# A state-space mixer in three written-out tiles instead of four looped ones, with the next tile's operands made inside the current tile

**Profile.** The page is one execution under the profiler, slowest core; times in us unless marked ns, Lnnn a source line. Parts: engine busy times, 40 slices in busy tenths (PEclk is TensorE's granted clock), DMA queues, the critical chain, the costliest instruction groups (busy, mean ns, idle before and its releaser), DMA issues.

```text
span 1754.4 us, 28598 instructions
## 1 busy us (share of the span) xinstructions
PE 1504.4 (86%) x11093; PEld 1352.1 (77%) x11093; DVE 1034.0 (59%) x1341; ACT 649.9 (37%) x733; POOL 168.6 (10%) x119
## 2 busy tenths in 40 slices
PE   3796559859696977789999989999699999999993
PEld 2795335428595866479999979899499999999993
DVE  3555554263434535455544655757588888788785
ACT  2102222222120211134433222533466776677761
POOL 1101003300000000010005420315100000000000
PEclk9898779867685767889999989999699999999996
DMA  8344689920202021224444343335278888888881
GB/s 345 105 158 165 222 306 329 379 96 1 97 0 96 1 96 62 108 76 157 151 162 165 116 179 121 120 112 182 99 279 324 298 304 305 318 301 300 315 299 64
DMA packets 48526, 320.88 MB, mean 183 GB/s; under 512 B 6016, under 2 KB 6160, under 8 KB 19344
## 3 DMA queue, kind: packets, MB, share of 16 engines
q1 hardware_dynamic: 41328, 292.53, 45.8%
q0 software_dynamic: 7136, 27.47, 4.4%
HBM read 315.59 MB, written 4.39 MB: 182 GB/s over the span
## 4 chain that ended last, share of the span: by engine, by line
PE 69%; DVE 11%; issue 9%; ACT 4%; DVEq 2%; DMA 2%; POOL 1%; ACTq 0%; SPq 0%; POOLq 0%
PE ps L320 31%; PE ps L1425 8%; PE ps L2244 4%; PE ps L2246 4%; PE ps L2245 4%; PE ps L340 2%; PE ps L2195 2%; PE ps L458 2%; ACT wexp L309 1%; PE ps L758 1%; PE ps L1415 1%; PE ps L949 1%; DVE hT L2377 1%; PE ps L386 1%; PE ps L2218 1%
## 5 line engine op out<-in xcount | busy, mean ns | idle before, releaser
L2164 DVE TENSOR_TENSOR wexp<-ring,wexp 128x2816 fp32r<-128x2816 f32 x98 | 302.9, 3091 | 65.5 <-ACT wexp L309 65.3
L320 PE MATMUL ps<-hx_hi,wsplit 128*128 128x320 f32 x1120 | 252.0, 314 | 22.8 <-DVE hx_lo L437 18.3
L309 ACT ACTIVATE wexp<-ring 128x2816 fp32r<-128x2816 f32 x98 | 250.8, 2560 | 27.3 <-PE ps L2246 27.2
L320 PEld LDWEIGHTS ps<-hx_hi,wsplit 128*128 128x128 f32 x1120 | 191.4, 192 | 23.6 <-issue 23.6
L320 PE MATMUL ps<-hx_lo,wsplit 128*128 128x320 f32 x560 | 175.5, 313 | 0.0
L2244 PE MATMUL ps<-wexp,xg_hi 128*128 128x352 f32 x512 | 168.4, 329 | 2.7 <-DVE xg_lo L2382 2.7
L2246 PE MATMUL ps<-wexp,xg_lo 128*128 128x352 f32 x512 | 165.3, 323 | 0.0
L2245 PE MATMUL ps<-wexp,xg_hi 128*128 128x352 f32 x512 | 165.0, 322 | 0.0
L1425 PE MATMUL ps<-arena 128*128 128x128 f32 (+1 forms) x960 | 142.4, 324 | 9.6 <-ACT arena L1382 8.9
L1425 PEld LDWEIGHTS ps<-arena 128*128 128x128 f32 (+1 forms) x960 | 138.0, 235 | 14.8 <-ACT arena L1382 10.5
L299 DVE TENSOR_TENSOR wsplit<-ring,wsplit 128x2048 fp32r<-128x2048 f32 (+1 forms) x49 | 115.2, 2352 | 30.7 <-ACT wsplit L309 30.1
(11 more groups left out here) (387 smaller groups left out, 2710.5 us busy)
## 6 DMA issues: line engine op xcount, KB each, us to landing
ring<-in_exp_w SPq DMA_DIRECT2D x100, 1408.0 KB, 7.5
ring<-in_w_mod SPq DMA_DIRECT2D x48, 1024.0 KB, 7.9
ring<-in_ffn_gu SPq DMA_DIRECT2D x22, 1024.0 KB, 4.8
arena<-in_cache_v POOLq DMA_DIRECT2D x64, 256.0 KB, 5.7
arena<-in_cache_k SPq DMA_DIRECT2D x64, 256.0 KB, 5.9
ring<-in_w_in_o SPq DMA_DIRECT2D x16, 1024.0 KB, 4.9
ring<-in_w_in_e SPq DMA_DIRECT2D x13, 1024.0 KB, 4.8
ring<-in_ffn_down SPq DMA_DIRECT2D x8, 1408.0 KB, 5.9
```

The costliest lines, as they stand in the source:

```text
L309: return nc.scalar.activation(out, in_, ACT.Copy)
L320: mm = nc.tensor.matmul(out, u, v, start=first and p == 0, stop=last and p == 2)
L2164: eng.tensor_tensor(lo, ring[:, expert_slot(j), :], hi.bitcast(F32), ALU.subtract).then_inc(lo_exp, 1)
```

**Old kernel.**

| | us |
|---|---|
| median of three runs | 1756.62 (1755.41 to 1758.41) |
| profiled execution | 1756.74 |
| its span | 1754.4 |
| TensorE busy | 1504.4 (86% of the span) |
| VectorE busy | 1034.0 (59%) |
| ScalarE busy | 649.9 (37%) |

**Computes.**

```
def _rwkv7_scan(r, w, k, v, kk, a, s0):
    '''S_t = S_{t-1} (diag(w_t) - kk_t (kk_t*a_t)^T) + v_t k_t^T ;  y_t = S_t r_t.'''
    def step(s, inp):
        r_t, w_t, k_t, v_t, kk_t, a_t = inp
        sa = jnp.einsum('nhvk,nhk->nhv', s, kk_t)
        s = (s * w_t[:, :, None, :] - sa[..., None] * (kk_t * a_t)[:, :, None, :]
             + v_t[..., None] * k_t[:, :, None, :])
        return s, jnp.einsum('nhvk,nhk->nhv', s, r_t)
```

**Patch.** There are three tiles, written out one after the other without loops (TILES). The third holds all eight sample sequences, 8 tokens in 16 slots each, in eight chunks. Two sequences share a block of 32 partitions; so B and K are copied twice, once with the odd and once with the even blocks of 16 set to zero (ScalarE, `evenodd`), and a chunk's product reads the whole block of 32. The masks for 32 slots become masks for 16; one of them and `evenodd` come by a new load (`rwkv_masks`, 66 KB) ahead of the load of the states. A sample tile has no ET mask.

The next tile's operands are made inside the current tile: ScalarE's exponentials after s4 (`exps_scalar`), VectorE's products in three portions (`scaled_vector`), and TensorE's turn ahead of the last chunk step (`turn_tensor`). Their places in SBUF are the matrices MT and RW and a set of chunk ends for each tile. For tile 1 they are in the preparation, and so is modulation unit 8; three units are left, one after each tile.

Step s1 alternates the lower and the upper head (`beside`), the banks' steps are now "s1a" (two banks of each head) and "s1b". The 64-row product and MT times V move behind the squares of both heads. TensorE doesn't wait for the output addition ahead of the modulation unit, but ahead of s1 of the next tile.

```
+    TILES = ((0, 0), (0, 1), (1, 0))
+    MOD_AFTER = (7, 8, 9)
...
+    def exps_scalar(t):
+        col, stg, comp, n = tile_views(t)
+        for dst, src, s_ in ((ex1, cum, -KAPPA), (ex2, cum, KAPPA), (ex3, cumprev, -KAPPA)):
+            last = nc.scalar.activation(comp(dst), col(src), ACT.Exp, scale=s_)
+        last.then_inc(r_exps, 1)
...
+        if TILES[t][0]:
+            nc.vector.memset(st[:, rows[0]:rows[-1] + 1, :], 0.0)
...
+        dve.wait_ge(r_pe, P_.at("s1a"))
         for h in range(2):
             m, b = mats[h], 4 * h
...
+            masked(m["A0"], b, cst["low16"])
+            last = masked(m["A1"], b + 1, cst["up16"])
+            if part == 0:
+                last = masked(m["ET"], b + 1, cst["up32off"])
+            last.then_inc(r_dve, 1)
...
+            if t + 1 < len(TILES):
+                if s_ == "s4":
+                    scaled_vector(dve, t + 1, (stQ, stK))
+                if s_ == "s5":
+                    scaled_vector(dve, t + 1, (stB, stV))
...
+        if t + 1 < len(TILES):
+            dve.drain()
+            scaled_vector(dve, t + 1, (stR,))
...
+        copies("s2", (("A2", 0), ("A3", 1)))
+        copies("s3", (("A0", 0), ("A1", 1)))
+        if part == 0:
+            copies("s4", (("A2", 0),))
+        else:
+            for name, tok in (("ET", tokB), ("MT", tokK)):
+                for x in range(2):
+                    last = nc.scalar.activation(mats[x][name], tok, ACT.Identity,
+                                                scale=evenodd[:, x:x + 1])
+            last.then_inc(r_act, 1)
+        if t + 1 < len(TILES):
+            exps_scalar(t + 1)
...
+        def beside(b, l, r):
+            for k in range(4):
+                for h in range(2):
+                    last = mm_(ps[:, 4 * h + b, k * P:k * P + P], head(l, h, k), head(r, h, k),
+                               start=True, stop=True)
...
+        pe.wait_ge(r_act, A_.at("tok"))
+        if t:
+            pe.wait_ge(r_dve, rdve[t - 1].at("yt"))
+        pe.wait_ge(mod_ready, (MOD_AFTER[t - 1] if t else MOD_AFTER[0] - 1) + 4)
+        beside(0, stQ, stB)
+        beside(1, stB, stQ).then_inc(r_pe, 1)
...
+        for cc in range(2, C):
+            chunk_products(cc)
+            chunk_step(cc - 1)
+        if t + 1 < len(TILES):
+            turn_tensor(pe, t + 1)
+        chunk_step(C - 1)
...
+        for t, u in enumerate(MOD_AFTER):
+            rtile_tensor(pe, t)
+            mod_tensor(pe, G_MOD1, u, u + 2)
```

More of the change, by code:

```diff
@@ L1243, in program, with n_chunks, both, tile_steps @@
-    ract = [Steps(r_act, ACRS[x], x * 2 * len(ACRS[0])) for x in range(2)]
+        scaled_vector(dve, 0, (stQ, stK, stB, stV))
+        scaled_vector(dve, 0, (stR,))
+        mod_vector(dve, 8)
+    TILES = ((0, 0), (0, 1), (1, 0))
+    MOD_AFTER = (7, 8, 9)
+    def n_chunks(part):
+        return 2 * 4 if part else 4
+    def both(*names):
+        return [f"{x}{h}" for x in names for h in range(2)]
+    def tile_steps(part):
+        last = n_chunks(part) - 1
+        pe = ["s1a", "s1b", "s20", "s21", "s2x"]
+        pe += both("s3", "s4", "s6") if part else both("s3", "s4", "s5", "s6", "s7", "s8")
+        pe += ["yr", "wc0", "wc1", "y0"]
+        dve = ["m10", "m11", "mt", "g0", "qx"]
+        dve += both("g1", "g2", "zf") if part else both("g1", "g2", "g3", "zf")
+        dve += ["rw", "ac0", "ac1", "s0"]
+        for c in range(2, last + 1):
+            pe += [f"wc{c}", f"y{c - 1}"]
+            dve += [f"ac{c}", f"s{c - 1}"]
+        act = ["tok"] + both("sq2", "sq4")
+        act += ["masked"] + both("z") if part else both("sq8", "z", "ez")
+        act += ["y0"] + [f"bd{c}" for c in range(n_chunks(part) if part else 1)]
+        return pe + [f"y{last}"], dve + [f"s{last}", "yt"], act
@@ new lines, in rtile_vector @@
+            if part == 0:
+                last = masked(m["ET"], b + 1, cst["up32off"])
+            last.then_inc(r_dve, 1)
+        dve.wait_ge(r_pe, P_.at("s1b"))
+        for h in range(2):
+            masked(mats[h]["MT"], 4 * h + 2, cst["up16" if part else "up32"])
+        for h in range(2):
+            last = masked(mats[h]["NT"], 4 * h + 3, up16incl if part else cst["up32incl"])
+        last.then_inc(r_dve, 1)
+        dve.drain()
+        for h in range(2):
+            m = mats[h]
+            last = nc.vector.tensor_tensor(heads4(m["G"]), heads4(m["A1"]),
+                                           ident.unsqueeze(1).to_broadcast([P, 4, P]), ALU.add)
@@ L1297, in rtile_vector @@
+        last.then_inc(r_dve, 1)
+        dve.wait_ge(r_pe, P_.at("s2x"))
+        for h in range(2):
+            masked(mats[h]["QT"], 4 * h + 2, up16incl if part else cst["up32incl"])
+        for h in range(2):
+            last = nc.vector.tensor_copy(heads4(mats[h]["X"])[:, :, 0:64],
+                                         ps[:, 4 * h + 3, 0:256].rearrange("p (k v) -> p k v", v=64))
+        last.then_inc(r_dve, 1)
+        for s_, src in (("s3", 2), ("s4", 3), ("s5", 1))[:3 - part]:
             for h in range(2):
@@ L1343, in chunk_state @@
             dve.drain()
-            if part == 0 and cc < 3:
+            if part == 0 and cc < C - 1:
                 for q in (0, 64):
@@ L1615, in rwkv_scalar @@
         rwkv_prep_scalar(act)
-        for part in range(2):
-            with act.Fori(0, 2) as i:
-                rtile_scalar(act, part, i)
-                mod_scalar(act, G_MOD1, i + (6 + 2 * part), i + (8 + 2 * part))
+        for t, u in enumerate(MOD_AFTER):
+            rtile_scalar(act, t)
+            mod_scalar(act, G_MOD1, u, u + 2)
         rwkv_post_scalar(act)
```

307 lines of the change are left out of this document (152 added, 155 removed).

**Outcome.** Faster: a run takes 6.5% less time than it did.

The changed kernel takes 1642.99 us (median) against 1757.51: the ratio is 0.9347, 95% interval 0.9332 to 0.9362, so 114.5 us less. Forecast were 1647.7 us and 1637 to 1668. The profiled execution took 1639.58 us, of which 1637.7 are span. Its span is 116.7 us shorter than that of before (1754.4); 3.4 us of it are this execution's lead over the median. Of the four executions behind the median one took 1878.14 us at a mean clock of 0.71 instead of 0.91, a slow state that the ratio leaves out.

What follows compares the result with a forecast made beforehand. Bound by a chain through TensorE, VectorE and ScalarE, no one engine or transfer. Stretches 395.8 + 33.0 + 30.2 + 31.4 + 30.2 + 21.3 + 47.9 = 589.8 against 698.76, 109.0 less than 1756.74: 1647.7 us, range 1637 to 1668.

Steps and rivals of the forecast that it cites:

- A: Whole kernel: the forecast case itself, 1647.7 us, chance 0.62.
- Start of tile 1: Preparation ahead of tile 1, one modulation unit moved there: products start at 395.8 us against 397.64, 1.8 less.
- Products of a tile: Each tile's product stretch, shortened by alternated halves: 33.0, 31.4 and 21.3 us for the three tiles, 27.8 less.
- rival C: First step of each tile: halves run one after another, products keep old times, 27.8 us back, 1675.5; chance 0.06.
- The warning at the forecast's end: Forecast wrong above all if first step is unpaired, or clock falls in the 2.7 us wait and s6 to s8 run at half.
- G wait: Prompt tiles, ahead of s6: TensorE idles 2.7 us until VectorE's last additions to G.
- Boundary: Chunks and way to the next tile's products: 30.2 us instead of 42.47 and 41.97, two boundaries 24.0 less.
- next late is the modulation unit: What would be late after the change: the modulation unit at each boundary, and VectorE's masks at each tile's start.
- One sample tile: Eight chunks in one sample tile instead of two: 47.9 us after its products; fourth tile gone, 55.2 less.
- B: First step of each tile: halves overlap but clock stays at 0.50 into the squarings, 11 us more, 1658.7; chance 0.14.
- D: Work inserted for each next tile is exposed in full: 9.2 us more than forecast, 1656.9; chance 0.10.
- E: Three written-out tiles: TensorE's code is delivered too slowly, slower than before; 45 ns a record eats 109 us; chance 0.01.

**Why the prediction was right, and where it was not.**

The forecast, 1647.7, was 4.7 us above the median and A, the case it forecast, is the one that happened. The ledger's end was forecast at 589.8 and was 582.0 and 585.5.

**Start of tile 1.** The forecast put the products 11.5 us behind the first bias addition of unit 7 (384.33 to 395.8). They came 11.4 behind it, 382.00 to 393.40, with unit 8 in 5.16 us (5.3 in the forecast) at a mixed clock and the turn in 1.91 at full clock, as argued:

```profile
382.00 1.16 DVE L369 TENSOR_SCALAR modT<-ps,bmod 128x9 f32<-128x9 f32 x8
...
383.25 5.16 PE L347 MATMUL ps<-ring,cT 128*32 128x256 f32 x64 [3.75 <-issue]
...
389.27 1.91 PE L1494 MATMUL ps<-consts,arena 128*128 128x128 f32 x16
```

The 2.4 us that it came too early lie ahead of the changed part. In other executions with the same code ahead of it, tile 1 starts anywhere from 392.0 to 398.1, so these 2.4 us are within what one execution differs from another. The distance from the bias addition is 11.40 to 12.46 us in them, and was 13.31 before: this part of the change is worth 0.9 to 1.9 us, against 1.8 in the sum, and the other 2.3 of the ledger's 4.24 are scatter ahead of it.

**Products of a tile.** The sum of the three terms, 85.7, met 86.6 and 89.8. The steps, too: 3.84 us for the paired step against 3.6, the wait for QT and X that ends 13.36 us into the tile against 13.4, and TensorE's idle time ahead of s6 2.16 and 2.36 against 2.7. For tile 1 the forecast took a mixed clock; nine profiles of ten have it, and the profile that the ledger rests on is the tenth, so its 31.46 against 33.0 is luck of that execution. What failed is rival C's price. "Then the products keep their old times (VectorE hides behind them): 27.8 back" set the whole gain of the products down to the overlap. Undoing the pairs brought back 7.7 (1.2 us of it in the first step of tile 2 at full clock, some 1.7 a fall of the clock in the sample tile); undoing the order of the 64-row product and MT times V, 17.5, by the ledger more clock than wait; the early report, 4.5. The overlap without the rest gave nothing. The forecast's step by step times of TensorE and VectorE hold all of these edits and came out right; its rival took only one of them away and put the old times in for all. The warning at the forecast's end came true in tile 2: the clock fell behind the G wait. That is 1.57 of the 1.8 us between 31.4 and 33.23.

**Boundary.** Forecast 30.2, measured 27.78 and 28.18. The term mis-sized is the unit: 5.2 us from a row at half clock, 3.66 measured, since the clock has risen during the turn ahead of the last chunk step. The third unit, without a turn ahead, took 5.08. The same turn "costs 1.2" in the forecast. It took 2.94 in place of a wait of 2.35, and gave 0.8 back in the step behind it. That the clock of the stretch ahead decides the unit was argued for tile 1's start and not for the boundary. What is late now, again as forecast ("next late is the modulation unit"): the unit, then ScalarE's copy of it, and behind that the token copies. Timeline of ScalarE:

```profile
449.96 0.38 ACT L359 ACTIVATE modrow<-ps 128x256 f32<-128x256 f32 x1 [20.89 <-issue]
450.46 1.57 ACT L1443 ACTIVATE arena<-ps 128x512 f32<-128x512 f32 x3
451.91 0.68 ACT L1445 ACTIVATE arena<-ps 128x256 f32<-128x256 f32 x2
```

The turn was done at 445.1, but ScalarE's program has the unit's copy ahead of the token copies. VectorE's bias additions end at 452.07 anyway, so putting them first would give at most some 0.4 us a boundary. It wasn't tried.

**One sample tile.** The rest of it was forecast at 47.9 and took 46.03. The first step of the eight ran at full clock, and the steps are 4.58 us apart (546.00, 550.58, 555.16), against 4.61: the 16 columns of L1640 instead of 32 bring 0.03 a step. The masked copies on ScalarE, counted at 2.2, lay under other work.

**The rivals.** B (clock at half through the first step and into the squarings) did not come: in tile 2 the first step took 3.84 us in all ten of those profiles with alternated halves, and in the sample tile in all but two (5.27 and 5.21). In tile 1 nine of ten had the clock at half for part of the step (5.35 to 5.47). The row that spoke for B, 13.4 us at 0.50, belongs to the unpaired step: at its very place, behind the same turn and the same 2.22 us of idle time, the paired step had the clock up before it ended in all four tiles of the kernel before with pairs alone. D (inserted work exposed in full): refuted by the boundaries, shorter than forecast, and by G waits no longer than forecast. E (code delivered too slowly): the kernel before, written out, took the same time.

**What stays open.** The operands inside the tile and TensorE not waiting for the output addition were never undone one by one. The experiments that undo a part add up to 28.8 + 17.5 + 8.5 + 7.7 + 6.8 + 4.5 = 73.8 of 114.5 us. The sum is rough, since the parts are not independent (the moved 64-row products are paired products too), some of it is the clock's scatter, and 2.95 of the 28.8 is that kernel's own wait. The other 40.7 I ascribe to these two parts and to the overlaps of parts with each other, but that is only argued: before, TensorE idled 5.94 us ahead of the turn for the operands and 2.27 ahead of the unit for the addition at a boundary.

**What to carry to other kernels.**

In a chain through several engines, take stock of an edit by the order in which results are reported and waited for, not by the work that it shortens: a step that got 8 us shorter gave nothing in the kernel before, and moving two products back among the ones that the chain needs cost 17 in the fast one. A wait of TensorE that is removed can be worth more than its length, since the clock may fall behind it (2.36 us of wait and 1.57 of clock here, though the fall came behind 10 of 15 such waits, and one profile says little of it); so fill it with work that must be done anyway, as the turn does. And test a gain's parts by undoing them one at a time in the fast kernel, and one of them alone in the slow one: the two answers differ (7.7 us and nothing for the pairs).

**What the runs showed of the hardware.**

Products with 64 rows of weights on the two halves of the array start 6 to 7 ns apart when alternated, 112 ns a pair, and even in runs of eight they overlap where the halves change (36 records start in two us when alternated, 28 in runs of eight). The Trainium skill (TensorE: Matmul & The Clock Gate, Part 3) says that products on distinct row groups run concurrently, with some 4 ns between starts; these runs agree that they run concurrently, with 6 to 7 ns between starts.

That a step of TensorE has no gap doesn't settle its clock. In the kernel before, the first step of 64 records ran 13.4 us without a gap and at 0.50 from end to end, in each of four tiles; with the two halves alternated, at the same place, the clock rose inside the step in each of four. In the kernel with eight records of a half in a row it also came back inside the step (at 402.4 and 528.7). Why is not shown.

The same program can differ in it. The same 64 records took 3.84 us in one profile and 5.47 in the other, at the same place and with the same idle time of 2.22 us ahead of them. The G wait of 2.16 to 2.37 us was followed by a fall to 0.50 in 10 of the 15 places where eight profiles have it (7.09 to 7.32 us for 48 records) and not in the other five (5.63 to 5.74). A wait of 1.77 us at that place, in the kernel with two sample tiles, had none behind it (5.75).

And a clock of 0.50 rose to 1.00 at 444.4 while the 16 transposes of the turn ran, and 1.4 us behind the start (451.12 to 452.5) of the turn in the kernel that has it behind the step. So the transposes didn't keep it down there, whatever it was that raised it.
